# A hybrid decoder step on one core: split last gate unit in the group merge, an earlier semaphore clear, and another order of products in the output stage and the first expert round

**Profile.** The page is one execution under the profiler, slowest core; times in us unless marked ns, Lnnn a source line. Parts: engine busy times, 40 slices in busy tenths (PEclk is TensorE's granted clock), DMA queues, the critical chain, the costliest instruction groups (busy, mean ns, idle before and its releaser), DMA issues. The chain is left out here.

```text
span 1375.7 us, 21322 instructions
## 1 busy us (share of the span) xinstructions
PE 1322.3 (96%) x8751; PEld 781.5 (57%) x8751; DVE 622.0 (45%) x1309; ACT 322.2 (23%) x694; POOL 131.6 (10%) x162
## 2 busy tenths in 40 slices
PE   5899999999999999989999999999999999999998
PEld 3344445887667566656667566788873333333333
DVE  6744353332544146870293144443675632222258
ACT  4200000355665210122322222111221111101114
POOL 0000002003300042010000000000001211111110
PEclk9999999999999999999999999999989999999999
DMA  9524433332801263322411284530057999999776
GB/s 360 140 92 133 151 114 121 103 110 94 301 28 34 69 215 116 118 62 75 92 57 50 95 257 141 196 113 31 32 207 268 359 414 409 403 412 407 319 284 253
DMA packets 123473, 248.97 MB, mean 181 GB/s; under 512 B 24315, under 2 KB 87691, under 8 KB 114137
## 3 DMA queue, kind: packets, MB, share of 16 engines
q1 hardware_dynamic: 101808, 201.39, 40.8%
q0 software_dynamic: 11952, 31.63, 6.2%
q10 hardware_dynamic: 9618, 14.60, 3.0%
HBM read 208.30 MB, written 46.24 MB: 185 GB/s over the span
## 5 line engine op out<-in xcount | busy, mean ns | idle before, releaser
L2542 PE MATMUL psum<-ring,big 128*128 128x256 f32 x512 | 116.7, 386 | 0.0
L2691 PE MATMUL psum<-w_gate_up,u_rows 128*32 128x512 f32 x608 | 107.9, 597 | 2.0 <-ACT u_rows L2858 1.4
L1415 PE MATMUL psum<-h_t,ring 128*128 128x352 f32 x352 | 106.7, 461 | 0.3 <-PEq L1004 0.3
L2542 PEld LDWEIGHTS psum<-ring,big 128*128 128x128 f32 x512 | 97.9, 194 | 13.7 <-issue 0.4
L2691 PE MATMUL psum<-ring,u_rows 128*32 128x512 f32 x576 | 99.1, 594 | 0.7 <-ACT u_rows L2858 0.7
L1415 PEld LDWEIGHTS psum<-h_t,ring 128*128 128x128 f32 x352 | 65.9, 190 | 35.9 <-issue 0.9
L2714 PE MATMUL psum<-big 128*32 128x512 f32 x736 | 85.2, 604 | 0.0
L559 PE MATMUL psum<-big,u_rows 128*128 128x512 f32 x168 | 74.5, 593 | 1.0 <-DVE big L893 1.0
L2211 PE MATMUL psum<-big,h_t 128*128 128x352 f32 x192 | 62.2, 470 | 1.9 <-PEq L2164 1.9
L2868 ACT ACTIVATE big<-psum 128x256 f32<-128x256 f32 x23 | 8.8, 383 | 225.9 <-PE psum L2691 225.9
L3263 DVE TENSOR_SCALAR v_new<-u_rows,v_new 128x512 f32<-128x512 f32 x46 | 25.1, 546 | 77.5 <-PE psum L2714 76.7
(11 more groups left out here) (569 smaller groups left out, 2121.0 us busy)
## 6 DMA issues: line engine op xcount, KB each, us to landing
big<-in_w_exp_down SPq DMA_DIRECT2D x32, 1024.0 KB, 12.9
ring<-in_w_ada SPq DMA_DIRECT2D x24, 1024.0 KB, 7.8
w_gate_up<-in_w_exp_gate SPq DMA_DIRECT2D x13, 1024.0 KB, 12.0
w_gate_up<-in_w_exp_up SPq DMA_DIRECT2D x13, 1024.0 KB, 17.3
ring<-in_w_exp_gate SPq DMA_DIRECT2D x13, 1024.0 KB, 9.9
ring<-in_w_exp_up SPq DMA_DIRECT2D x13, 1024.0 KB, 13.3
ring<-in_w_in SPq DMA_DIRECT2D x11, 1024.0 KB, 7.4
h_t<-tmp_gates SPq DMA_DIRECT2D x48, 176.0 KB, 2.6
```

The costliest lines, as they stand in the source:

```text
L1415: m = T_.matmul(gate_bank(u)[:, 0:CW], w_[:, k, c0:c0 + P], ht3[:, k, j * CW:(j + 1) * CW], start=(k == 0), stop=(k == KT - 1))
L2542: m = T_.matmul(bank[2 * (i % 2) + b // 2][0:r, (b % 2) * WB:(b % 2 + 1) * WB], merged_t[:, k, t * P:t * P + r], w[:, k, :], start=(k == 0 ...
L2691: m = T_.matmul(bank[i][at, :], x_t[i][:, k * P + CHUNK * c:k * P + CHUNK * (c + 1)], w_gu[use_of(e, GSLOTS)[0]][:, :, k, :], start=(k == ...
```

**Timings so far.**

| what | value |
|---|---|
| runs | 1370.01, 1373.47, 1380.83 us |
| profiled execution | 1377.44 us; span in the trace 1375.7 us |
| PE busy | 1322.3 us, 96% |
| DVE, ACT, POOL busy | 622.0, 322.2, 131.6 us |
| mean granted TensorE clock | 0.985 |

**Task.**

```
wgt = jax.nn.softmax(jnp.stack(lses, axis=0), axis=0)
attn = jnp.sum(wgt[..., None] * jnp.stack(outs, axis=0), axis=0).reshape(n, t, ATTN_OUT_WIDTH)
...
gates = jax.nn.sigmoid(h @ p['w_mgate'][l] + p['b_mgate'][l])
g_ssm, g_attn = jnp.split(gates, 2, axis=-1)
merged = g_ssm * ssm_branch + g_attn * attn_branch
return merged @ p['w_out'][l], hr, hi, new_kv
...
gsel = jnp.argmax(lg, axis=-1)                 # one of 4 groups of experts
w_top, e_top = lax.top_k(pe, TOP_K_IN_GROUP)   # two of its 8 experts
...
for e in range(N_EXPERTS):
    hid = jax.nn.silu(x @ p['w_exp_gate'][l, e]) * (x @ p['w_exp_up'][l, e])
    out = out + combine[:, e:e + 1] * (hid @ p['w_exp_down'][l, e])
```

**Modification.**

- **Group merge.** `s_mrg` is raised after each of the two parts. The list's last unit is cut in two halves of four matmuls: behind the first PE waits for part 1 and turns tiles 0 to 4, behind the second it waits for part 2 and turns tiles 5 to 8. ACT copies tiles 0 to 4, DVE the others.
- **Semaphores.** Those of the blocks before the SSM block are cleared by POOL at that block's start, ahead of its memsets. The clear and the second barrier behind it are gone; the SSM block's semaphores are not cleared.
- **Output stage.** The turns, routes, ranks and finds stand at other quarters; ACT's `exponentials(0)` and DVE's copy of the first part's slots come later.
- **First expert round.** ACT copies the turned hidden rows in place of DVE; `down(0)` is parted around `find_last(1)` and `turn_x(1)`.
- **Last loop.** The two semaphores of a tile's two sets of rows are one, waited for at the sum.

```diff
-        FILL = {"start": 2, "params": 1, "c_h0": 1, "merge": 5, "merged": 3}
+        FILL = {"start": 2, "params": 1, "c_h0": 1, "merge": 5, "merged": 2, "halves": 1}
...
-                    pe.wait_ge(s_mrg, 1)
                     pe.wait_ge(s_or, GROUPS)
-                    for t in range(NT):
...
+                    for part, (_, t0, t1) in enumerate(MERGE):
+                        for k in range(part * KT // 2, (part + 1) * KT // 2):
+                            m = T_.matmul(gate_bank(u)[:, 0:CW], w_[:, k, c0:c0 + P], ht3[:, k, j * CW:(j + 1) * CW],
+                                          start=(k == 0), stop=(k == KT - 1))
+                        if part:
+                            m.then_inc(s_gu, 1)
+                        pe.wait_ge(s_mrg, part + 1)
+                        for t in range(t0, t1):
+                            if t >= 2:
+                                pe.wait_ge(s_ate, t - 1)
...
-                    dve.sem_inc(s_mrg, 1)
-                    for t in range(NT):
+                        dve.sem_inc(s_mrg, 1)
+                    dve.wait_ge(s_ate, MERGE[0][2])
+                    for t in range(MERGE[1][1], NT):
...
                     finish("merged")
+                    for t in range(MERGE[0][2]):
+                        act.wait_ge(s_atp, t + 1)
+                        A.copy(attn_t[:, :, t * P:(t + 1) * P], bank[t % 2][:, 0:2 * P].rearrange("p (c n) -> p c n", c=2)).then_inc(s_ate, 1)
+                    finish("halves")
...
+            nc.clear_and_free_semaphores(front_sems[:before_ssm])
...
-        nc.clear_and_free_semaphores(front_sems)
-        nc.all_engine_barrier()
...
                     out_block(i, 0)
-                    if i == 2:
-                        turn_h2(0)
+                    if i == 3:
+                        route(1)
+                    if i == 7:
+                        rank(0)
+                    if i == 8:
+                        find(0)
                     out_block(i, 1)
+                    if i >= 2:
+                        turn_h2(i - 1 if i > 2 else 0)
+                    out_block(i, 2)
...
-                    if i == NT - 1:
-                        find(1)
...
+                keep_busy(2, bank[3])
+                find(1)
+                keep_busy(1, bank[3])
                 turn_last()
...
                 turn_hid(0)
+                down(0, range(0, 2))
                 find_last(1)
-                down(0)
+                down(0, range(2, 3))
+                turn_x(1)
+                down(0, range(3, 4))
                 members()
-                turn_x(1)
...
+                    if i == 6:
+                        exponentials(0)
+                        A.activation(spare[:, 0:1], spare[:, 1:2], ACT.Sqrt)
...
+                    if b == 0:
+                        act.wait_ge(s_th, 1)
+                        A.activation(turned(hid_t[0]), bank[6][:, 0:2 * P].rearrange("p (k c) -> p k c", k=2), ACT.Copy).then_inc(s_thc, 1)
...
-                copy_hid(0)
...
-                        for i, (rows, s_rows) in enumerate(((gr, s_fa), (gs, s_fb))):
-                            dve.wait_ge(s_rows[t], 16 * n + 16)
+                        dve.wait_ge(s_fab[t], 32 * n + 32)
+                        for i, rows in enumerate((gr, gs)):
```

More of the change, by code:

```diff
@@ L2450, in _ @@
                     for t in [TT] + [t for t in ADD_ORDER if t != TT]:
-                        for rows, s_rows, row0 in ((gr, s_fa, 0), (gs, s_fb, TOKENS)):
-                            sp.dma_start(rows[t][0:rows_of(t), :], scratch["expert_rows"][row0 + t * P:row0 + t * P + rows_of(t), :]).then_inc(s_rows[t], 16)
+                        for rows, row0 in ((gr, 0), (gs, TOKENS)):
+                            sp.dma_start(rows[t][0:rows_of(t), :], scratch["expert_rows"][row0 + t * P:row0 + t * P + rows_of(t), :]).then_inc(s_fab[t], 16)
                     sp.wait_ge(s_ldn, n + 1)
@@ L2702, in turn_hid, with down @@
                     m.then_inc(s_th, 1)
[L2704 to L2713, removed]
-                                m = T_.matmul(down_bank(b, f)[at, :], turned(hid_t[b % 2])[:, k, at],
-                                              w_dn[use_of(e, DSLOTS)[0]][:, k, f * 512:(f + 1) * 512], start=(k == 0), stop=(k == 1))
-                    m.then_inc(s_dn, 1)
+                def down(b, parts=range(4)):
+                    if 0 in parts:
+                        pe.wait_ge(s_thc, b + 1)
+                        weights_here(b, s_wdn, 16)
+                        if 1 <= b < ROUNDS - 1:
+                            pe.wait_ge(s_dna, b)
+                            pe.wait_ge(s_dnd, b)
+                    for x in parts:
+                        f, k = x // 2, x % 2
+                        for c, e in enumerate(experts_of(b)):
+                            at = slice(CHUNK * c, CHUNK * (c + 1))
+                            m = T_.matmul(down_bank(b, f)[at, :], turned(hid_t[b % 2])[:, k, at],
+                                          w_dn[use_of(e, DSLOTS)[0]][:, k, f * 512:(f + 1) * 512], start=(k == 0), stop=(k == 1))
+                    if 3 in parts:
+                        m.then_inc(s_dn, 1)
                 def overflow_found(q):
@@ L2783, in _ @@
                     out_s = PAIR[ADD_ORDER.index(TT) % 4]
-                    for s_rows in (s_fa, s_fb):
-                        pe.wait_ge(s_rows[TT], 16 * n + 16)
+                    pe.wait_ge(s_fab[TT], 32 * n + 32)
                     pe.sem_inc(s_lseen, 1)
@@ L2796, in _ @@
                         if t in BY_PRODUCT:
-                            for rows, s_rows in ((gr, s_fa), (gs, s_fb)):
-                                pe.wait_ge(s_rows[t], 16 * n + 16)
-                                pe.sem_inc(s_lseen, 1)
+                            pe.wait_ge(s_fab[t], 32 * n + 32)
+                            pe.sem_inc(s_lseen, 1)
+                            for rows in (gr, gs):
                                 for f in range(2):
@@ L2844, in _ @@
                     act.dma_start(scratch["h2_rows"][t * P:t * P + r, :], h2_row[i % 2][0:r, :]).then_inc(s_h2s[i % 2], 16)
-                    if i in (5, 7):
-                        exponentials((i - 5) // 2)
+                    if i == 7:
+                        exponentials(1)
                         A.activation(spare[:, 0:1], spare[:, 1:2], ACT.Sqrt)
@@ L3010, in choose @@
                     dve.wait_ge(s_lgc, b)
-                    if g == 1:
-                        dve.wait_ge(s_tp, 1)
-                        c.step(dve, V.tensor_copy(found0[:, :], FOUND))
                     def wide(v, w):
@@ L3045, in choose @@
                         tt(earlier[:, i, :], earlier[:, i - 1, :], both[:, i - 1, :], ALU.add)
+                    if g == 1:
+                        dve.wait_ge(s_tp, 1)
+                        c.step(dve, V.tensor_copy(found0[:, :], FOUND))
                     dve.sem_inc(s_cnt, 1)
```

38 lines of the change are left out of this document (18 added, 20 removed).

**After the run.** Change in run time: -0.54%.

The changed kernel takes 1365.53 us (median of 20 runs, 1361.04 to 1370.75), the kernel before 1372.37 (20 runs, 1368.81 to 1380.83). The ratio is 0.9946, 95% interval 0.9933 to 0.9959: by the ratio 7.4 us less, between 5.6 and 9.2 (the medians lie 6.84 apart). Forecast were 10.75 less and 1362.7, with a range of 1355 to 1371.

A forecast was written before the change was run, and what follows sets the result against it. PE, busy 96% of the span, was taken as the bound, so only its work, waits and low-clock stretches counted. Eight steps summed to 10.75 us saved from the median 1373.47, giving 1362.7, with a range of 1355 to 1371.

The forecast's parts named there:

- step 1: Group merge: splitting the last unit and turning five tiles early takes their turns off the block's tail, 2.4 us saved (0.7 to 3.0).
- Step 2: Behind the SSM block: PE's idle time and the slow clock on the next 24 records both go, 3.2 us saved (1.3 to 3.8).
- Step 7: First expert round: turning round 1's rows inside the down product removes PE's wait for ACT's copy, 1.1 us saved (0 to 1.15).
- Step 8: Last loop: joined semaphores make DVE's first addition wait for both row sets, 1.3 us lost (2.0 to 0).
- first two rivals: The slow clock stays, about 1369 us, chance 0.2; and more is won, 1360 us, chance 0.18.
- 3 to 5 output stage: Output stage: waits at first turn and route, and slow clock behind rank and find, go: 0.9, 2.7 and 1.35 us saved.
- 6 behind the last tile: Behind the last tile's products: moved products that nobody reads lie in PE's waits for DVE, 0.4 us saved (0 to 0.4).
- step 5: Output stage, find of the first part: parted from route by large products, the slow quarters behind recover, 1.35 us saved (0 to 1.35).
- The slow clock stays: Rival: small products or other waits still hold the clock down, only idle time goes, about 1369 us; chance 0.2.
- The weights absorb it: Rival: weight transfers end when they did, PE only waits longer in the expert rounds, 1374.8 us; chance 0.07.
- The slower rival: The clear at the SSM block's start delays PE's turn of the sample rows; 1388 us at a 40 us clear; chance 0.04.
- More is won: Rival: the high ends, 1360 us, and some microseconds more where further low-clock stretches recover; chance 0.18.

The follow-up runs named there:

- b_again: The kernel before, unedited, run once more for a second profile: 1373.03 us.
- z: The changed kernel with rank and find of the first part back together behind the routes of tiles 5 and 6: 1364.30 us, ratio 0.9953.
- y_clear: The kernel before with only the semaphore clear moved, the second barrier gone and the last loop's waits joined: 1372.20 us, ratio 0.9999.

**Why the prediction was right.**

The range and the sign held; the sum was 3.3 us too large. That it came so near is in part luck: step 1 won 0.7 more than said, steps 2, 7 and 8 came out worse by 1.3, 0.7 and 1.1. And a range of 16 us took in the first two rivals too. Term by term, with the means over the profiles of either form in place of one execution:

| step | forecast | from the pieces | how |
|---|---|---|---|
| 1 merge | -2.4 | -3.1 | 8.52 against 11.67, mean of five |
| 2 clear and barrier | -3.2 | -1.9 | idle -1.6; the excess came once in five, 1.7 / 5 = 0.3 |
| 3 to 5 output stage | -4.95 | -4.5 | 136.24 against 140.70 |
| 6 behind the last tile | -0.4 | -0.6 | last tile's route to round 0's turn: 13.0 against 13.6 |
| 7 first round | -1.1 | -0.4 | with the rounds behind it: 284.8 in the mean of six parted, 285.2 of five whole with DVE's copy; without them 12.0 against 11.9 |
| 8 joined waits | +1.3 | +2.4 | loop 55.7, mean of five joined, against 53.3 |
| sum | -10.75 | -8.1 | measured -7.4 (-9.2 to -5.6) |

**Steps 1 and 6** held, and the gain of the merge was larger than said: from DVE's end of part 2 to the SSM block it is 608.13 - 605.75 = 2.4 us where it was 612.37 - 606.96 = 5.4, and these 3.0 are the high end of step 1, five tiles at 0.60.

**Step 2 failed in "I let both go".** The idle went as said, a little more (1.62 against 1.34). The 1.87 of slow records behind it was taken for the place's own; b_again and three others have the same idle and no excess.

**Steps 3 to 5** came out near their sum, but step 5's account of it isn't shown. The waits of 0.87 and 0.77 went, and so did the slow pairs, in all nine profiles with the new order; which of its moves took them away is open, since z's one profile has none with rank and find back together, and its ten runs leave doubt. By the Trainium skill, "TensorE: Matmul & The Clock Gate", section "Why this matters for your kernels", I had said that a stretch without idle gaps has nothing to win. What that section warns of are gaps longer than the two of this stage, so the stage doesn't test it. Elsewhere the runs go beyond it: behind a gap of 1.34 in the first round, also shorter than the section's, the down product was slow in seven of eight profiles.

**Step 7 failed in what PE does until the landing.** The rows landed when it said, 8.2 behind the end of the gate and up products, but its low end came true, and worse: PE, which used to multiply until the rows were there, now stands 2.28 in the midst of the product, and the turns and the last quarter behind run at 0.58 of the clock. The reckoned gain of 1.1 became a loss of 0.1 to 0.8 from round 0 to 1 against the whole product at 11.6. The -0.4 of the table comes from the rounds, where the slow stretch behind the weight load came in two of these six profiles and in four of the five others; that the edit did this is not shown.

**Step 8** had the mechanism and half the price: 1.1 for the addition that starts late (y_clear), and then, in three of five profiles, 1.6 to 2.9 more since the longer wait of PE lowered its clock for the 16 products behind.

**The rivals.** The slow clock stays: half true; it left the output stage, stayed in the first round, where the kernel before has it too, and came up in the loop. The weights absorb it: no; SP's waits for PE's down products are 206.1 us in 20 waits against 208.9, and the loads moved with PE:

```profile
SPq L2389 <- PE psum L2733: 206.1, 20, 13.4
```

The slower rival, the clear at the SSM block's start: no wait before the turn of the sample rows. More is won: no.

**What to carry to other kernels.**

Price idle time from one profile, but a stretch at low clock only from several: count in how many executions it comes, and take that share. A wait joined or moved into the midst of PE's work can cost twice, its length and the slow products behind it, so let PE stand, if it must, where little follows, and put on the other engine first what PE waits for and the work that can wait behind it.

**What the runs showed of the hardware.**

The granted clock differs between executions of the same program at the same places: 32 records of 128x512 took 3.64 us behind a wait of 1.34 in one profile and 5.1 to 6.3 in seven, 24 of 128x352 took 7.34 or 9.03 behind the same idle of 1.92, and a pair of quarters 7.07 or 8.84. Behind waits of 1.8 to 2.4 us in the last loop the 16 products took 9.1 to 10.4 in three of five profiles and 7.45 in two; with waits of 1.33 or less they took 7.45 in all nine. Behind the longest wait for a weight load in the rounds the clock fell in seven of eight profiles with 1.83 to 2.36 us of wait and in none of six with 1.79 or less. In one profile small products standing together without a wait ahead of them were followed by pairs of quarters at 7.07 and 7.15, the lengths at full clock.
